# NSA and forgetting-attention scores: one head per half of the array and per PSUM bank, instead of zero-padded keys

## The chip, the cores and the metric

The kernel runs on one core of one Trainium2 chip. The metric is device time in microseconds from the first to the last instruction and what the launch puts around it, median of several runs. The kernel before takes 1178.83 us (three runs, 1178.04 to 1180.24).

## The reference, cut to what matters

One transformer layer over 256 tokens of 1024 features. A projection feeds three groups of heads of 64 features each: 8 NSA heads (four query heads share one of two key/value heads, g = 0 and 1), 4 forgetting heads and 4 stick-breaking heads. Then come an output projection, a layer norm, a mixture of 32 experts (top 4) and a second layer norm. The scores that the change touches are these:

```python
# NSA, selected and window branch: q of head (g, r) with the key of group g
s_s = einsum('bgrqd,bgqkd->bgrqk', qb, k_sel) * scale - slopes * dist_sel
s_w = einsum('bgrqd,bgkd->bgrqk', qb, k_win) * scale - slopes * dist_w
# forgetting heads: q and k of the same head
s = einsum('bhqd,bhkd->bhqk', qb, k) * scale + c[q] - c[k]
# each: masked softmax over k, then times the values
```

With 256 tokens, 4 blocks of 64 keys and a window of 512, selection and window keep every causal key, so each of these is plain causal attention with a bias. All arithmetic is fp32.

## The kernel before, in words

Everything is written out by hand for five engines, with semaphores. Each engine runs its list in order; nothing is scheduled automatically.

**Stages.** The token features are transposed and projected (24 projections, `project(0..23)`, lines 780 to 806); attention runs in ten units; the output projection, layer norm, router and gather follow; then 32 experts are streamed, 12 MB of weights each, through two gate/up slots and one down slot; a last layer norm ends it.

**Attention units.** `units` (line 287) lists eight NSA units (selected and window for r = 0 to 3) and two forgetting units. A unit is a pair of heads, whose 64 features lie in partitions 0 to 63 and 64 to 127 of one tile. A unit goes through: `scores(u)` on TensorE into banks 2 and 3; `ttr(u)` on VectorE (line 1374: adds the bias, takes row maxima, writes to SBUF); `exps(u)` on ScalarE; `scale(u)` on VectorE; `transposes(u)` on TensorE into banks 4 and 5; `pta(u)`/`ptb(u)`, copies by ScalarE and VectorE; `values(u)` on TensorE.

**Order of TensorE.** The loop `for t in range(NSA + 3)` issues in round t: `scores(t)`, `transposes(t - 2)`, `values(t - 3)`, `project(12 + t)`, and in the last rounds the gate sums and gate rows of the forgetting heads. VectorE and ScalarE have loops of the same rounds. The stick-breaking and forgetting stage follows: `sb_scores(0)`, `project(22)`, `scores(8)`, `sb_scores(1)`, `project(23)`, `scores(9)`, `transposes(8)`, `sb_sums`, and so on. `scores(8)` waits until VectorE has taken the gate rows out of banks 2 and 3 (`fb_ok`); `scores(u)` waits for `ttr(u - 1)`, the reader of the same banks.

**How scores were made.** The key tiles `kzs`, `kzw` and `fkz` hold each key twice over: a copy for the first head with zeros in partitions 64 to 127, and one for the second head with zeros in 0 to 63. GpSimd clears the tiles at the start (line 459; ScalarE and VectorE wait for six clears, `zer`); ScalarE writes the two halves from PSUM with two instructions (lines 566 to 568). The matmul then contracts over all 128 partitions and streams both heads' keys: 2 x 128 columns for the first 128 queries into bank 2, 2 x 256 for the others into bank 3 (lines 848 and 849).

**Weights of the experts.** SyncE issues all loads. Five gate/up chunks and four down chunks of the first expert pair are issued when the attention and output projection are done with their memory (lines 385 to 397); later chunks are issued as TensorE finishes with the slots (`next_gu`, `next_dn`).

Of the kernel before, what the change touches and what calls it, by code (L numbers as in the profile page):

```python
# [13 lines left out]
P = 128  # L14
TOKENS = 256
TB = TOKENS // P
D = 1024
KT = D // P
DH = 64
# [26 lines left out]
V_SEL, V_WIN, V_GATE, V_FOX, V_F, V_SB, V_COLS = 0, 128, 256, 280, 536, 540, 796  # L46
# [6 lines left out]
def slope(head):  # L53
    return 2.0 ** (-8.0 * (head + 1) / 8)

def hybrid_layer(nc, x, w_in, b_in, pos_k, pos_v, w1_k, w2_k, w1_v, w2_v, g_out, w_out, ln1_g, ln1_b,
                 router_w, router_b, w_gu, b_gu, w_dn, b_dn, ln2_g, ln2_b, out):
    with ExitStack() as ctx:
# [3 lines left out]
        def sem(name):  # L63
            return ctx.enter_context(nc.semaphore(name))
# [25 lines left out]
        def carver(region):  # L90
            at = [0]

            def take(cols, **shape):
                a = region[:, at[0]:at[0] + cols]
                at[0] += cols
                if shape:
                    names = " ".join(shape)
                    a = a.rearrange(f"p ({names}) -> p {names}", **shape)
                return a
            return take  # L100
# [8 lines left out]
        take = carver(S2[:, :])  # L109
# [6 lines left out]
        take = carver(S2[:, KT * TOKENS:])  # L116
# [4 lines left out]
        take = carver(S2[:, :])  # L121
# [17 lines left out]
        sel = take(2 * SLOTS, e=2, s=SLOTS)  # L139
# [5 lines left out]
        take = carver(K[:, :])  # L145
# [26 lines left out]
        take = carver(reg_b)  # L172
        QUARTER = GU // GU_CHUNKS
        qn = take(4 * TOKENS, r=4, t=TOKENS)
        kzs = take(512, g=2, t=TOKENS)
        kzw = take(512, g=2, t=TOKENS)
        bV = take(V_COLS)
        kv2_at = 4 * TOKENS + 2 * 512 + V_COLS
        kv2 = [take(576, g=2, t=288) for _ in range(2)]
        take = carver(reg_b[:, QUARTER:])  # L180
        w1 = [take(2048, j=16, n=P) for _ in range(2)]
        kvp = [[take(288) for _ in range(2)] for _ in range(2)]
        fq = take(512, j=2, t=TOKENS)
        fkz = take(1024, j=2, h=2, t=TOKENS)
        bk = take(512, j=2, t=TOKENS)
        bqz = take(1024, j=2, h=2, t=TOKENS)
        V = take(TB * V_COLS, b=TB, c=V_COLS)
# [4 lines left out]
        take = carver(reg_b[:, QUARTER:QUARTER + 4096])  # L192
# [3 lines left out]
        take = carver(reg_b[:, QUARTER + 4096:QUARTER + 4096 + 4 * 288])  # L196
# [3 lines left out]
        take = carver(reg_b[:, kv2_at:QUARTER])  # L200
# [5 lines left out]
        take = carver(S2[:, 5888:])  # L206
# [8 lines left out]
        take = carver(reg_a[:, 0:GU // 2])  # L215
# [11 lines left out]
        take = take_b  # L227
# [16 lines left out]
        PB = [ctx.enter_context(nc.psum_tensor(f"PB{i}", [P, 512], F32)) for i in range(8)]  # L244
# [8 lines left out]
        s = {n: sem("s_" + n) for n in names}  # L253
# [188 lines left out]
        def _(pool):  # L442
# [13 lines left out]
                      allow_small_or_imprecise_dtypes=True).then_inc(s["tables"], 1)  # L456
            pool.iota(dist[:, P:384], [[1, 256]], base=-P, channel_multiplier=-1,
                      allow_small_or_imprecise_dtypes=True).then_inc(s["tables"], 1)
            for t in (kzs, kzw, fkz, bqz, kv2[0], kv2[1]):
                pool.memset(t, 0.0).then_inc(s["zer"], 1)  # L460

            link(pool.memset(le_ones, -1.0))
# [68 lines left out]
        def _(act):  # L531
# [11 lines left out]
                   .then_inc(s["xt_sb"], 1)  # L543

            act.wait_ge(s["kvp_ok"], 1)
            act.wait_ge(s["zer"], 6)

            def bias_copy(dst, src, name, p0, p1):
                return act.activation(dst, src, ACT.Identity, bias=cols[p0:p1, bcol[name]:bcol[name] + 1])

            def evict(n):
                name = outputs[n]
                if name not in by_act:
                    return
                act.wait_ge(s["proj"], n + 1)
                ps = bank_of(n)
                if name in ("kc", "vc"):
                    d = kv2[0 if name == "kc" else 1]
                    bias_copy(d[0:64, 0, 0:256], ps[0:64, 0:256], name, 0, 64)
                    bias_copy(d[64:128, 1, 0:255], ps[64:128, 1:256], name, 64, 128)  # L560
                    bias_copy(d[64:128, 0, 0:255], ps[0:64, 1:256], name, 0, 64)
                    bias_copy(d[0:64, 1, 0:256], ps[64:128, 0:256], name, 64, 128).then_inc(s["ev_act"], 1)
                elif name in ("bk0", "bk1"):
                    bias_copy(bk[:, int(name[-1]), :], ps[:, 0:256], name, 0, 128).then_inc(s["ev_act"], 1)
                else:
                    d = {"ks": kzs, "kw": kzw, "fk0": fkz[:, 0], "fk1": fkz[:, 1]}[name]
                    bias_copy(d[0:64, 0, :], ps[0:64, 0:256], name, 0, 64)
                    bias_copy(d[64:128, 1, :], ps[64:128, 0:256], name, 64, 128).then_inc(s["ev_act"], 1)

            for n in range(len(early)):  # L570
                evict(n)
# [190 lines left out]
        def _(pe):  # L762
            mm_, tr = pe.matmul, pe.transpose

            def mm(o, l, r, start, stop):
                return mm_(o, l, r, start=start, stop=stop, skip_group_check=True)  # L766
# [3 lines left out]
            for b4 in range(4):  # L770
                for k in (2 * b4, 2 * b4 + 1):
                    for b in range(TB):
                        ins = tr(PB[b4][:, (k % 2) * 256 + P * b:(k % 2) * 256 + P * b + P],
                                 x_sb[:, b, P * k:P * k + P], ident)
# [39 lines left out]
            for j in range(16):  # L814
                for kv in range(2):
                    t = kvp[kv][j // 8]
                    c = 36 * (j % 8) + 2 * (j // 8)
                    a = t[:, c:c + 32]
                    ins = mm(PB[4][32 * kv:32 * kv + 32, 0:P], a, w1[kv][:, j, :], j == 0, j == 15)
# [13 lines left out]
            for b in range(TB):  # L833
                for r in range(4):
                    ins = mm(PB[4][:, 128 * b + 32 * r:128 * b + 32 * r + 32], qn[:, r, P * b:P * b + P], kcz,
                             b == 0 and r == 0, True)
# [2 lines left out]

            def scores(u):  # L840
                kind, r = units[u]
                q, kz = {"sel": (qn, kzs), "win": (qn, kzw), "fox": (fq, fkz[:, r] if kind == "fox" else None)}[kind]
                if u >= 1:
                    pe.wait_ge(s["ttr"], u)
                if u == NSA:
                    pe.wait_ge(s["fb_ok"], 1)
                b0, b1 = PB[2], PB[3]
                mm(b0[:, 0:256], q[:, r, 0:P], kz[:, :, 0:P], True, True)
                mm(b1[:, :], q[:, r, P:256], kz[:, :, :], True, True).then_inc(s["sc"], 1)

            def transposes(u):
                pe.wait_ge(s["scaled"], u + 1)
# [49 lines left out]
            for t in range(NSA + 3):  # L902
                if t < NSA:
                    scores(t)
                if t == 1:

                    pe.wait_ge(s["pc"], 1)
                    for b in range(TB):
                        ins = tr(PB[5][:, P * b:P * b + P], Lc[:, P * b:P * b + P], ident)
# [97 lines left out]
            for b in range(TB):  # L1007
                for h in range(2):
# [3 lines left out]
                    for k in range(4):  # L1012
                        ins = tr(PB[x1t_bank(b, h)][:, P * k:P * k + P],
                                 x_sb[:, b, P * (4 * h + k):P * (4 * h + k) + P], ident)
# [7 lines left out]
                for k in range(KT):  # L1022
                    if k % 4 == 0:
                        pe.wait_ge(s["x1tsb"], 2 * b + k // 4 + 1)
                    q = 32 * (k % 4)
                    ins = mm(PB[b][q:q + 32, 0:P], rw[:, k, :], x1T[:, k, P * b:P * b + P], k < 4, k >= 4)
# [237 lines left out]
        def _(dve):  # L1264
# [16 lines left out]
            cp(cols, PB[7][:, 0:N_ROWS]).then_inc(s["kvp_ok"], 1)  # L1281
            dve.wait_ge(s["kvp_ok"], 1)
            dve.wait_ge(s["bv_ld"], 64)
            dve.wait_ge(s["zer"], 6)

            def evict(n):
                name = outputs[n]
# [21 lines left out]
            for kv in range(2):  # L1309
                even = kv2[kv].rearrange("p g (a j e) -> p g a j e", j=8, e=2)[:, :, :, :, 0]  # L1310
                for v in range(2):
                    c = 16 * kv + 8 * v
                    for g in range(2):
                        ins = tt(kvp[kv][v].rearrange("p (j a g) -> p g a j", j=8, g=2)[:, g], even[:, g],
                                 posT[:, c:c + 8].unsqueeze(1).broadcast_to([P, 18, 8]), ALU.add)
# [17 lines left out]
            for r in range(4):  # L1333
                for g in range(2):
                    ins = stt(cb[:, :, 2 * r + g, :], dc, slope(4 * g + r), cm, ALU.mult, ALU.add)
# [3 lines left out]
            for g in range(2):  # L1339
                ins = cp(hidV.rearrange("p (r g n) -> p r g n", r=4, g=2)[:, :, g, :],  # L1340
                         hidT[:, 32:64].rearrange("p (n g) -> p g n", g=2)[:, g, :].unsqueeze(1).broadcast_to([P, 4, 16]))
# [32 lines left out]
            def ttr(u):  # L1374
                kind, r = units[u]
                dve.wait_ge(s["sc"], u + 1)
                if u >= 3:
                    dve.wait_ge(s["pts"], 2 * (u - 2))
                l, m = L[u % 3], mx[u % 3]
                for c in range(4):  # L1380
                    qb, h = c // 2, c % 2
                    w = (P, 256)[qb]
                    src = PB[2 + qb][:, w * h:w * h + w]
                    tab = (fbias if kind == "fox" else alibi)[:, 2 * r + h, (0, P)[qb]:(P, 384)[qb]]
                    dst = l[:, 256 * qb + w * h:256 * qb + w * h + w]
                    ins = dve.tensor_tensor_reduce(dst, src, tab, 1.0, -3.0e38, ALU.add, ALU.max, m[:, c:c + 1])
                link(ins)
                ts(nmx[u % 3], m, -1.0, None, ALU.mult).then_inc(s["ttr"], 1)
# [56 lines left out]
            for h in range(4):  # L1445
                ps = PB[2 + h // 2][:, 256 * (h % 2):256 * (h % 2) + 256]
                stt(fbias[:, h, 0:P], ps[:, 0:P], ncq[:, 0, h:h + 1], causal[:, 0:P], ALU.subtract, ALU.add)
                ins = stt(fbias[:, h, P:384], ps, ncq[:, 1, h:h + 1], causal[:, P:384], ALU.subtract, ALU.add)
# [70 lines left out]
            def in_order(a):  # L1519
                return a.rearrange("p (q m) -> p q m", q=P)  # L1520
# [60 lines left out]
            for j in range(1, MAX_EXTRA):  # L1581
                dst = nx[:, 0:N_EXPERTS] if j == MAX_EXTRA - 1 else n_sum[j % 2]
                ins = stt(dst, count, float(SLOTS + XSLOTS * j), n_sum[(j - 1) % 2], ALU.is_gt, ALU.add)
# [3 lines left out]
            for b in range(TB):  # L1587
# [5 lines left out]
                ins = cp(wts[:, 0:N_EXPERTS, b], lg[:, b, :])  # L1593
# [26 lines left out]
            for e in range(2):  # L1620
                for b in range(TB):
                    ins = ts(ohw[:, b, 64 * e:64 * e + 64], iota_s, posm[:, e, b:b + 1], wts[:, e, b:b + 1],
                             ALU.is_equal, ALU.mult)
# [114 lines left out]
            for b in range(TB):  # L1738
                for h in range(2):
                    c = slice(512 * h, 512 * h + 512)  # L1740
                    ins = stt(in_order(yf[:, b, c]), by_rows(x_sb[:, b, c]), ALPHA, in_order(PB[2 * b + h][:, :]), ALU.mult,  # L1741
                              ALU.add)
# [34 lines left out]
```

## Time and profile before

| | |
|---|---|
| median of 3 runs | 1178.83 us (1178.04 to 1180.24) |
| profiled execution | 1177.09 us, span 1174.9 us |
| mean granted TensorE clock | 0.973 of 2.4 GHz |
| PE busy, matmul / weight load | 1070.8 us (91%) / 461.1 us (39%) |
| DVE, ACT, POOL busy | 290.6, 147.7, 29.2 us |
| HBM read | 424.91 MB, mean 363 GB/s |

The span of the profiled execution lies within its 1177.09 us; the other 2.2 us are around it. Shares of busy time over the whole span say little here, since the first 200 us (projections, attention, router) and the rest (experts) have different limits. The rows below are therefore taken from stretches of time. PE is TensorE's matmuls, PEld its weight loads, DVE VectorE, ACT ScalarE, POOL GpSimd, SPq SyncE's queue of DMA issues. All matmuls that go through the helper `mm` stand under its line, L766.

### The profile page before, as it was taken

What the parts mean: (1) busy time and instruction counts of PE and PEld (TensorE: products, weight loads), DVE (VectorE), ACT (ScalarE), POOL (GpSimd) and SP (SyncE); (2) the same over time, 40 slices, a digit from 0 to 9 for tenths busy, and PEclk for the clock granted to TensorE, in tenths of its full rate; (3) what the DMA queues carried; (4) which work ended last, traced back from release to release, by engine and by line L of the source; (5) the groups of instructions that cost most, each with busy time, mean ns of one, the idle gap of its engine ahead of it and who ended that gap; (6) DMA issues with size and microseconds to landing.
All of it is one profiled execution on the core that took longest, in us unless ns stands there. A gap on an engine that the chain in (4) does not pass through costs nothing.

```text
span 1174.9 us, 14685 instructions
## 1 busy us (share of the span) xinstructions
PE 1070.8 (91%) x5364; PEld 461.1 (39%) x5365; DVE 290.6 (25%) x770; ACT 147.7 (13%) x313; POOL 29.2 (2%) x54
## 2 busy tenths in 40 slices
PE   7999898788999999999999879999999999999984
PEld 6777544332343433323232323434343333333331
DVE  2354654221212121221212212121212121212224
ACT  2043511110010111101010100101010100010100
POOL 3001300000000000000000000000000000000000
PEclk9999997888999999999999989999999999999997
DMA  9723439829999999999999989999999999999980
GB/s 310 269 88 72 184 153 399 343 90 377 426 427 426 427 426 426 427 426 427 426 426 426 426 351 423 426 426 427 426 427 426 427 427 428 424 427 424 426 337 36
DMA packets 48980, 426.32 MB, mean 363 GB/s; under 512 B 5033, under 2 KB 8922, under 8 KB 16154
## 3 DMA queue, kind: packets, MB, share of 16 engines
q1 hardware_dynamic: 48378, 425.37, 87.6%
q10 hardware_dynamic: 576, 0.61, 0.2%
q8 instruction: 16, 0.26, 0.1%
q14 instruction: 10, 0.08, 0.0%
HBM read 424.91 MB, written 1.05 MB: 363 GB/s over the span
## 4 chain that ended last, share of the span: by engine, by line
PE 59%; DMA 29%; DVE 9%; issue 2%; SPq 1%; ACT 1%; DVEq 0%
PE PB L766 57%; DMA WB<-in_w_down_dram 28%; DVE S L1632 2%; DVE S L1633 2%; DVE S L1635 1%; DVE S L1638 1%; PE PB L1123 1%; DMA WB<-in_w_in_dram 1%; DVE S L1530 0%; DVE K L1513 0%; DVE S L1741 0%; DVE S L1496 0%; SPq L330 0%; DVE WB L1415 0%; DVE S L1658 0%
## 5 line engine op out<-in xcount | busy, mean ns | idle before, releaser
L766 PE MATMUL PB<-WB,S 128*64 128x512 f32 (+5 forms) x3456 | 758.4, 595 | 30.8 <-DMA WB<-in_w_down_dram 21.4
L766 PEld LDWEIGHTS PB<-WB,S 128*64 128x64 f32 (+2 forms) x3456 | 255.6, 140 | 513.6 <-issue 440.2
L1632 DVE TENSOR_SCALAR S<-PB 128x512 f32<-128x512 f32 (+1 forms) x34 | 35.5, 1045 | 478.6 <-PE PB L766 478.6
L766 PE MATMUL PB<-S 32*64 32x512 f32 (+5 forms) x464 | 108.1, 586 | 3.2 <-ACT S L700 1.4
L1676 DVE COPY S<-PB 64x512 f32<-64x512 f32 x32 | 21.9, 684 | 264.9 <-PE PB L766 264.9
L704 ACT ACTIVATE S<-S 128x512 f32<-128x512 f32 x32 | 20.2, 630 | 473.0 <-DVE S L1632 473.0
L766 PE MATMUL PB<-S,X 128*128 128x128 f32 x512 | 66.1, 284 | 1.0 <-DVE S L1574 1.0
L766 PEld LDWEIGHTS PB<-S,X 128*128 128x128 f32 x512 | 61.8, 198 | 13.3 <-issue 12.2
L766 PE MATMUL PB<-S,WB 128*128 128x256 f32 (+2 forms) x336 | 60.2, 377 | 1.0 <-ACT S L542 0.5
L766 PEld LDWEIGHTS PB<-S 32*64 32x64 f32 (+5 forms) x464 | 33.1, 147 | 65.2 <-issue 58.0
L766 PEld LDWEIGHTS PB<-S,WB 128*128 128x128 f32 (+1 forms) x336 | 46.5, 170 | 12.3 <-issue 2.1
L720 ACT ACTIVATE S<-PB 64x512 f32<-64x512 f32 x32 | 19.0, 594 | 255.0 <-PE PB L766 255.0
L766 PE MATMUL PB<-WB 128*32 128x128 f32 (+8 forms) x276 | 45.9, 353 | 4.4 <-DVE WB L1461 2.8
L1123 PE MATMUL PB<-K,S 128*128 128x128 f32 x128 | 21.4, 290 | 24.6 <-DVE S L1638 24.6
L766 PEld LDWEIGHTS PB<-WB 128*64 128x64 f32 (+2 forms) x276 | 29.4, 152 | 16.4 <-issue 12.2
L1633 DVE TENSOR_SCALAR S<-PB 128x512 f32<-128x512 f32 (+1 forms) x34 | 35.8, 1053 | 0.1
L1123 PEld LDWEIGHTS PB<-K,S 128*128 128x128 f32 x128 | 13.8, 143 | 41.2 <-DVE S L1638 36.3
L520 POOL TENSOR_TENSOR K<-K 128x1 f32<-128x1 f32 x4 | 3.9, 984 | 997.4 <-DVE K L1526 997.4
L708 ACT ACTIVATE S<-PB 128x512 f32<-128x512 f32 x32 | 19.1, 597 | 66.0 <-PE PB L1123 66.0
L1635 DVE SCALAR_TENSOR_TENSOR S<-S 128x512 f32<-128x512 f32 (+1 forms) x34 | 23.5, 691 | 1.2
L1638 DVE TENSOR_TENSOR S<-S 128x512 f32<-128x512 f32 (+1 forms) x34 | 23.5, 691 | 1.2
L668 ACT ACTIVATE S<-PB 128x512 f32<-128x512 f32 x32 | 19.1, 597 | 15.2 <-PE PB L766 15.2
(208 smaller groups left out, 345.9 us busy)
## 6 DMA issues: line engine op xcount, KB each, us to landing
WB<-in_w_gate_up_dram SPq DMA_DIRECT2D x128, 2048.0 KB, 23.9
WB<-in_w_down_dram SPq DMA_DIRECT2D x128, 1024.0 KB, 21.7
WB<-in_w_in_dram SPq DMA_DIRECT2D x3, 2048.0 KB, 15.8
WB<-in_w_in_dram SPq DMA_DIRECT2D x1, 2144.0 KB, 10.9
WB<-in_w_in_dram SPq DMA_DIRECT2D x2, 1024.0 KB, 10.6
WB<-in_w_out_dram SPq DMA_DIRECT2D x2, 1024.0 KB, 9.7
WB<-in_w_out_dram SPq DMA_DIRECT2D x1, 2048.0 KB, 7.9
WB<-in_w_in_dram SPq DMA_DIRECT2D x1, 1040.0 KB, 12.7
```

Source lines behind the costliest of these rows:

```text
L520: pool.tensor_tensor(st[:, o + 2:o + 3], st[:, o + 1:o + 2], half[:, 0:1], ALU.pow).then_inc(s["lnp"], 1)
L668: act.activation(xg[:, 4 * h:4 * h + 4, :].rearrange("p k s -> p (k s)"), PB[bank][:, :], ACT.Copy)\
L704: act.activation(act_sb, gt, ACT.Sigmoid, scale=SWIGLU_ALPHA).then_inc(s["sig"], 1)
L708: act.activation(actT[:, :, :].rearrange("p c s -> p (c s)"), PB[bank][:, :], ACT.Copy)\
L720: act.activation(ysb[64 * e:64 * e + 64, 1, :], PB[7][64:128, :], ACT.Copy).then_inc(s["ysb_ok"], 1)
L766: return mm_(o, l, r, start=start, stop=stop, skip_group_check=True)
L1123: ins = tr(PB[5][:, P * c:P * c + P], act_sb[:, P * c:P * c + P], ident)
L1632: ts(by_rows(g), in_order(gate), LIMIT, None, ALU.min).then_inc(s[g_ok], 1)
L1633: ts(by_rows(u), in_order(up), LIMIT, -LIMIT, ALU.min, ALU.max).then_inc(s[clip], 1)
L1635: stt(u, u, 1.0, g, ALU.add, ALU.mult).then_inc(s[upg], 1)
L1638: tt(a, u, a, ALU.mult).then_inc(s[done], 1)
L1676: cp(ysb[64 * e:64 * e + 64, 0, :], PB[7][0:64, :]).then_inc(s["ysb_dv"], 1)
```

## The change

The keys are kept once, unpadded (`ks`, `kw`, `fk`). `scores(u)` issues four matmuls instead of two. Each contracts over the 64 partitions of one head only: weights `q[d, ...]` and moving `k[d, ...]` with `d` = partitions 0 to 63 for the first head and 64 to 127 for the second. The first head's scores go to bank 2, the second's to bank 3; within a bank the first 128 queries (128 keys) take columns 0 to 127, the others (256 keys) columns 128 to 383. `ttr` reads from the new places. ScalarE evicts each of `ks`, `kw`, `fk0`, `fk1` with one instruction over 128 partitions instead of two over 64. GpSimd no longer clears the three key tiles, and `zer` counts to 3. Tiles behind the keys move up in memory.

```diff
-        kzs = take(512, g=2, t=TOKENS)
-        kzw = take(512, g=2, t=TOKENS)
+        ks = take(TOKENS)
+        kw = take(TOKENS)
...
-        fkz = take(1024, j=2, h=2, t=TOKENS)
+        fk = take(512, j=2, t=TOKENS)
...
-            for t in (kzs, kzw, fkz, bqz, kv2[0], kv2[1]):
+            for t in (bqz, kv2[0], kv2[1]):
                 pool.memset(t, 0.0).then_inc(s["zer"], 1)
...
-                    d = {"ks": kzs, "kw": kzw, "fk0": fkz[:, 0], "fk1": fkz[:, 1]}[name]
-                    bias_copy(d[0:64, 0, :], ps[0:64, 0:256], name, 0, 64)
-                    bias_copy(d[64:128, 1, :], ps[64:128, 0:256], name, 64, 128).then_inc(s["ev_act"], 1)
+                    d = {"ks": ks, "kw": kw, "fk0": fk[:, 0], "fk1": fk[:, 1], "bk0": bk[:, 0], "bk1": bk[:, 1]}[name]
+                    bias_copy(d, ps[:, 0:256], name, 0, 128).then_inc(s["ev_act"], 1)
...
-                b0, b1 = PB[2], PB[3]
-                mm(b0[:, 0:256], q[:, r, 0:P], kz[:, :, 0:P], True, True)
-                mm(b1[:, :], q[:, r, P:256], kz[:, :, :], True, True).then_inc(s["sc"], 1)
+
+                for b in range(TB):
+                    for h in range(2):
+                        d = slice(DH * h, DH * h + DH)
+                        ins = mm(PB[2 + h][:, P * b:P * b + P + P * b], q[d, r, P * b:P * b + P], k[d, 0:P + P * b],
+                                 b == 0, True)
+                ins.then_inc(s["sc"], 1)
...
-                    src = PB[2 + qb][:, w * h:w * h + w]
+                    src = PB[2 + h][:, P * qb:P * qb + w]
```

TensorE in round 3 of the loop, from the projection of round 2 to the first value matmuls. PB2 and PB3 hold scores, PB4 and PB5 transposed probabilities, PB6 outputs; S2 holds the projections' input. Before:

```order
L766 MATMUL PB0<-S2,WB 128x256 x8
L766 MATMUL PB2<-WB 128x256
L766 MATMUL PB3<-WB 128x512
L861 MATMUL PB4<-K,WB 128x128
L862 MATMUL PB4<-K,WB 128x128
```

and now:

```order
L763 MATMUL PB0<-S2,WB 128x256 x8
L763 MATMUL PB2<-WB 128x128
L763 MATMUL PB3<-WB 128x128
L763 MATMUL PB2<-WB 128x256
L763 MATMUL PB3<-WB 128x256
L862 MATMUL PB4<-K,WB 128x128
L863 MATMUL PB4<-K,WB 128x128
```

Two matmuls of 768 columns in all have become four of 768 columns in all, with 64 partitions each; their neighbours are the same.

ScalarE's evictions of the two key projections among the early ones, between those of the compressed keys and the first work on the compression. PB0 and PB1 hold the projections. Before:

```order
L549 ACTIVATE WB<-PB0,WB 64x256 x2
L549 ACTIVATE WB<-PB1,WB 64x256 x2
L574 ACTIVATE S2<-S2 64x128
```

and now:

```order
L549 ACTIVATE WB<-PB0,WB 128x256
L549 ACTIVATE WB<-PB1,WB 128x256
L571 ACTIVATE S2<-S2 64x128
```

Two instructions over half the partitions are one over all of them; nothing else moves on this engine.

## Rows read from the trace of the kernel before

**Rows 1.** The page: granted TensorE clock and DMA share, in tenths, 40 slices.
```profile
PEclk9999997888999999999999989999999999999997
DMA  9723439829999999999999989999999999999980
```
**Rows 2.** The chain that ended last, in order of time: start, us, what.
```profile
43.78 15.51 PE PB L766 x110
...
109.60 8.80 PE PB L766 x50
...
133.84 0.97 DVE WB L1460
...
135.94 6.00 PE PB L766 x20
```
**Rows 3.** Timeline, PE, round 3: start, us, engine, line, rows*columns, shape, count.
```profile
68.20 1.45 PE L766 MATMUL PB<-WB 128*128 128x256 f32 x4
69.49 0.27 PE L861 MATMUL PB<-K,WB 128*128 128x128 f32 x1
...
70.04 0.27 PE L863 MATMUL PB<-K,WB 128*128 128x128 f32 x1
70.24 0.88 PE L766 MATMUL PB<-WB 128*64 128x256 f32 x8
71.05 3.72 PE L766 MATMUL PB<-S,WB 128*128 128x256 f32 x16
74.61 1.45 PE L766 MATMUL PB<-WB 128*128 128x256 f32 x4
```
**Rows 4.** Timeline of PE, cut after the first projection pass of that round.
```profile
71.05 0.48 PE L766 MATMUL PB<-S,WB 128*128 128x256 f32 x1
```
**Rows 5.** Groups by shape, PE, 53 to 130 us: busy us, mean ns.
```profile
L766 PE MATMUL PB<-S,WB 128*128 128x256 f32 x128 | 29.5, 383 | 0.0
```
**Rows 6.** Timeline of PE: 64-row matmuls after an expert's overflow block.
```profile
278.51 1.99 PE L766 MATMUL PB<-S 64*128 64x512 f32 x8 [0.71 <-ACT S L700]
```
**Rows 7.** Timeline of weight loads in that stretch.
```profile
279.04 0.19 PEld L766 LDWEIGHTS PB<-S 64*128 64x128 f32 x2 [0.24 <-issue]
```
**Rows 8.** Timeline of PE, second stage: scores(8) with sb_scores(1), then scores(9).
```profile
124.92 2.82 PE L766 MATMUL PB<-WB 128*128 128x256 f32 x8 [1.58 <-DVE WB L1448]
...
131.02 1.45 PE L766 MATMUL PB<-WB 128*128 128x256 f32 x4
```
**Rows 9.** Timeline of DVE in that stage.
```profile
125.14 0.68 DVE L1455 COPY WB<-PB 128x512 f32<-128x512 f32 x1
125.74 0.41 DVE L1296 TENSOR_TENSOR WB<-PB,WB 128x256 f32<-128x256 f32 x1
126.48 0.29 DVE L1386 CUSTOM_DVE_ANT_0 WB<-PB,WB 128x128 f32<-128x128 f32 x1 [0.33 <-PE PB L766]
...
132.51 0.29 DVE L1386 CUSTOM_DVE_ANT_0 WB<-PB,WB 128x128 f32<-128x128 f32 x1 [0.66 <-PE PB L766]
```
**Rows 10.** Timeline of ACT in that stage.
```profile
127.98 0.40 ACT L585 ACTIVATE WB<-WB 128x128 f32<-128x128 f32 x1 [0.40 <-DVE WB L1388]
...
132.77 1.58 ACT L635 ACTIVATE WB<-WB 128x768 f32<-128x768 f32 x2
```
**Rows 11.** One stretch: us, busy of PE, PEld, DVE, ACT, POOL; clock, DMA, GB/s.
```profile
135.60:139.00 3.40, 3.06 (x5) 1.85 (x6) 3.33 (x9) 2.28 (x10) 0.00 (x0) 0.50 1.04 420
```
**Rows 12.** Timeline: GpSimd's six clears, and an eviction of keys by ScalarE.
```profile
3.33 3.81 POOL L460 MEMSET WB<- 128x512 f32 x6
...
14.19 1.91 ACT L549 ACTIVATE WB<-PB,WB 64x256 f32<-64x256 f32 x4 [3.90 <-PE PB L766]
...
25.21 0.95 ACT L549 ACTIVATE WB<-PB,WB 64x256 f32<-64x256 f32 x2 [2.50 <-PE PB L766]
```
**Rows 13.** Timeline of SyncE's DMA issues, 120 to 300 us.
```profile
174.59 1.81 SPq L352 DMA_DIRECT2D WB<-in_w_down_dram  x4
...
260.54 6.30 SPq L347 DMA_DIRECT2D WB<-in_w_gate_up_dram  x4
```

More of the change, by code:

```diff
@@ L174, in hybrid_layer @@
         qn = take(4 * TOKENS, r=4, t=TOKENS)
-        kzs = take(512, g=2, t=TOKENS)
-        kzw = take(512, g=2, t=TOKENS)
+        ks = take(TOKENS)
+        kw = take(TOKENS)
         bV = take(V_COLS)
-        kv2_at = 4 * TOKENS + 2 * 512 + V_COLS
+        kv2_at = 4 * TOKENS + 2 * TOKENS + V_COLS
         kv2 = [take(576, g=2, t=288) for _ in range(2)]
@@ L545, in _ @@
             act.wait_ge(s["kvp_ok"], 1)
-            act.wait_ge(s["zer"], 6)
+            act.wait_ge(s["zer"], 3)
             def bias_copy(dst, src, name, p0, p1):
@@ L562, in evict @@
                     bias_copy(d[0:64, 1, 0:256], ps[64:128, 0:256], name, 64, 128).then_inc(s["ev_act"], 1)
-                elif name in ("bk0", "bk1"):
-                    bias_copy(bk[:, int(name[-1]), :], ps[:, 0:256], name, 0, 128).then_inc(s["ev_act"], 1)
-                else:
-                    d = {"ks": kzs, "kw": kzw, "fk0": fkz[:, 0], "fk1": fkz[:, 1]}[name]
-                    bias_copy(d[0:64, 0, :], ps[0:64, 0:256], name, 0, 64)
-                    bias_copy(d[64:128, 1, :], ps[64:128, 0:256], name, 64, 128).then_inc(s["ev_act"], 1)
+                else:
+                    d = {"ks": ks, "kw": kw, "fk0": fk[:, 0], "fk1": fk[:, 1], "bk0": bk[:, 0], "bk1": bk[:, 1]}[name]
+                    bias_copy(d, ps[:, 0:256], name, 0, 128).then_inc(s["ev_act"], 1)
             for n in range(len(early)):
@@ L841, in scores @@
                 kind, r = units[u]
-                q, kz = {"sel": (qn, kzs), "win": (qn, kzw), "fox": (fq, fkz[:, r] if kind == "fox" else None)}[kind]
+                q, k = {"sel": (qn, ks), "win": (qn, kw), "fox": (fq, fk[:, r % 2])}[kind]
                 if u >= 1:
@@ L1283, in _ @@
             dve.wait_ge(s["bv_ld"], 64)
-            dve.wait_ge(s["zer"], 6)
+            dve.wait_ge(s["zer"], 3)
             def evict(n):
```

## The prediction

> **What bounds the kernel now.** I read the page first, then the chain of waits in order of time, then timelines of single rounds. In the slices the DMA engines are at nine tenths or more from the tenth slice almost to the end, and at two to four tenths in the third to sixth (59 to 176 us): the experts keep them full, the attention does not [rows 1]. So the question is what bounds the attention, and whether time won there reaches the end.
>
> In the chain the stretch from 43.78 to 118 us belongs to PE almost without a break (110 instructions in 15.51 us at its start, 50 in 8.80 us near its end) [rows 2]. A timeline of one round shows why: scores start at 68.20, transposes follow at 69.49, values at 70.24, the projection at 71.05, the next scores at 74.61, each as soon as the one before allows [rows 3]. Inside a round PE waits for nobody; VectorE and ScalarE wait for PE. Time taken off PE in these rounds is therefore time off the path.
>
> Then VectorE enters. scores(8) start at 124.92 after 1.58 us of idle time that VectorE's forgetting bias ends [rows 8], and from 133.84 to 135.94 VectorE's softplus is on the chain before PE goes on [rows 2]. There the gain must be followed wait by wait.
>
> **The change part by part.**
>
> *Scores of an NSA unit, on PE.* Before: two matmuls, four passes, 69.49 - 68.20 = 1.29 us until the transposes start [rows 3], for 2 x (256 + 512) = 1536 columns. Now each head has its own 64 partitions: two passes of 128 columns and two of 256. A pass of 128 columns takes (70.04 - 69.49)/5 = 0.11 us; one of 256 takes 0.216: sixteen in 74.61 - 71.05 = 3.56 us, less 0.10 (below) [rows 3]. One head costs 2 x 0.11 + 2 x 0.216 = 0.65 us. Do the two heads run beside each other? The trace has that shape once: eight passes of 64 rows and 512 columns, alternating between the halves and writing to different banks, took 1.99 us [rows 6]. On the whole array 4096 columns would take 4096/1536 x 1.29 = 3.44 us, so the halves do overlap. I take 0.65 us for both heads.
>
> *The change of shape.* Scores used the same 128*128 shape as the projection before them and the transposes behind. Now a unit changes shape twice. The trace prices such a change at the values: from the last transpose at 70.04 to the values at 70.24 is 0.20 us where 0.11 is usual, so 0.09 us is lost [rows 3]. Then a weight load has nothing to hide behind: the first projection pass after the values lasts 0.48 us [rows 4] against a mean of 0.383 [rows 5], 0.10 us more for a load of 128 columns, which is what scores and transposes load as well. So 0.19 us a change, 0.38 us a unit.
>
> Net: 1.29 - 0.65 - 0.38 = 0.26 us a unit, and 8 x 0.26 = 2.1 us in the rounds. Both ends of what the trace leaves open: if the change of shape cost nothing, 0.64 a unit, 5.1 us; if the halves did not overlap, 0.65 + 0.65 + 0.38 = 1.68 us, a loss of 0.39 a unit, 3.1 us. I take 2.1, since it is next to the rows both for the overlap and for the change of shape.
>
> The Trainium skill, page "TensorEngine Tiling (Array Packing)", section "Overview" (Theoretical Speedup), gives up to 2x for a contraction of at most 64; by that figure alone the estimate would be the 5.1 us end. The same page's "Key Properties" says that a change of tiling mode drains the engine; by that rule, the trace agrees, with its 0.09 us.
>
> *Second stage.* scores(8) still start when VectorE frees the banks, at 124.92. Their last pass starts 0.10 + 0.22 + 0.216 us later, and the scores are out some 0.42 us after that (a 256-column pass of 0.383 and the signal), at 125.87 instead of 126.48; but VectorE is in another eviction until 126.15 [rows 9], so ttr(8) gains only 0.32. ScalarE's exponentials waited 0.40 us for that ttr [rows 10], so they and all of ScalarE's list up to the logarithms move up by 0.32; the first of the two logarithms, 132.77 + 0.79 = 133.56, ends at 133.24. On PE, sb_scores(1) need scores(8) done and VectorE's copy, 125.14 + 0.68 = 125.82 [rows 9]; they start streaming near 125.98 instead of 126.28 (124.92 + 0.07 + 1.29). That 0.30 passes through project(23) to scores(9), whose results come a further 0.44 earlier (0.64 less streaming, 0.19 for the change of shape), so ttr(9) starts at 131.77 rather than 132.51 and ends at 133.10. What is late next is the logarithm: softplus starts at 133.28 instead of 133.84. So this stage gives 0.56 us, and sb_sums on PE go from 135.94 to 135.38. Both ends: nothing (softplus held by ScalarE entirely) to 0.9 (0.30 + 0.64).
>
> *Evictions and clears.* Four pairs of half-height instructions on ScalarE (0.95 us a pair) become four single ones, but PE is not waiting: the pair at 25.21 runs inside the projection of 128x152 columns that is already under way. The six clears end at 7.14, long before the first eviction at 14.19 [rows 12]. Both cost and give nothing; if that cover were gone, four times half of 0.95, or 1.9 us, would be the gain. ttr does the same work on other banks: nothing.
>
> *Does it reach the end?* All weight loads of the first experts are issued behind PE's events; the last ones of the first set go out at 174.59 [rows 13], when the output projection is done. In 240 to 260 us DMA stands still, its buffers full, and starts again at 260.54 when PE frees the first gate/up chunks [rows 13]; from there the stream runs nearly full [rows 1]. So the stream's start hangs on PE, and 2.1 + 0.56 = 2.7 us go through to the end.
>
> **Sum.** The profiled execution: 1177.09 - 2.7 = 1174.4 us. It is 1.7 us below the median of 1178.83; I take the same difference for both kernels and predict 1178.83 - 2.7 = 1176.1 us. The three runs span 2.2 us, nearly the forecast gain.
>
> **Rivals.**
> 1. *The change of shape is cheaper, or more waits shorten.* The price of 0.19 comes from 64-column weights on one side; if it were half, a unit gains 0.45 and the sum is 3.6 + 0.6 = 4.2 us: 1174.6 us. For: ScalarE and VectorE get scores 0.44 us earlier. Against: PE, not they, holds the rounds.
> 2. *The clock takes it back.* From 135.6 to 139.0 the clock was at 0.50 (1.2 GHz) after some three us, before 135.94, in which PE had almost nothing to do [rows 2, 11]; slices 7 to 10 show more such stretches [rows 1]. The change moves PE's idle times and shortens its work; one more stretch of 3.4 us at half clock costs 1.7 us of the gain: 1178.83 - 2.7 + 1.7 = 1177.8 us, no measurable change. For: idle times stay where they are while work shrinks. Against: the idle stretch before 135.94 stays about as long (both its ends move).
> 3. *Weight loads don't hide within a half.* Then three further loads of 0.10 us lie open in every unit, 0.26 - 0.30 = -0.04, and the sum is about 0.3 lost in the rounds and as much won behind: 1178.8 us. Against: in the 64-row matmuls loads start at 279.04, when passes are still running [rows 7], and eight passes in 1.99 us leave no room. The Trainium skill, "TensorE: Matmul & The Clock Gate", section "Part 3: Packing small matmuls - row/col tiling", says that loads overlap running matmuls only where the row group differs; by that rule this rival would hold, and the trace disagrees (1.99 us).
> 4. *Slower: the halves run one after the other.* Place: every scores(u). Price: 0.39 us in each of eight rounds, and about 0.45 us in the second stage, where scores(9) come later: 3.1 + 0.5 = 3.6 us, 1182.4 us. It decides as soon as a unit takes over 1.29 us on PE, overlap included. For: the passes here are 128 and 256 columns, not the 512 of rows 6, and a head's two passes are issued together. Against: the same partitions, banks and alternation as in rows 6.
>
> **How the numbers follow.** The forecast 0.61, rival 1 0.13, rival 2 0.16, rival 3 0.04, rival 4 0.06. What tells faster from no change is about 0.2%, 2.4 us here, close to the forecast itself. Of the forecast's own spread (1.5 to 3.6 us and the runs' noise) a little over half lies beyond it: 0.35; with rival 1 faster is 0.48. Slower is rival 4 and a tail of rival 2: 0.08. The same is 0.44. The range from 1173.3 (5.5 us gained: no price for the change of shape) to 1179.3 (rivals 2 and 3 with noise) leaves out rival 4 and a little on either side.
>
> **What would show it.** Right: scores to transposes about 1.03 us instead of 1.29 in each round (0.09 of it before the scores' start), ttr starting about 0.44 us earlier after the end of the projection, the softplus of the stick-breaking heads 2.7 us earlier on the clock, and the first restart of gate/up loads near 257.9. Wrong: a unit's eight passes one after another (rival 4), or loads that stand between passes (rival 3); rounds shorter by 0.2 to 0.3 us and yet the end unmoved (rival 2, or a wait behind the attention that is not tied to PE).

## The result, and the profile after

The changed kernel takes 1170.39 us (median of four runs, 1170.01 to 1172.83) against 1178.52 us for the kernel before (four runs, 1178.04 to 1180.24): a ratio of 0.9934, with a 95% interval of 0.9915 to 0.9953, or 5.5 to 10.0 us gained. The prediction was 1176.1 us, with a range of 1173.3 to 1179.3: the sign was right, the gain about three times as large as forecast.

The execution profiled after took 1172.83 us with a span of 1170.2 us. It is the slowest of its four, while the 1177.09 us of the profiled execution before lie below all four timed runs of that kernel, so the two traces differ by less than the medians: 4.7 us in their spans. In the changed kernel the helper `mm` stands at L763, and most other lines have moved by one to three. Below, L is a line of kernel.py, and a row's bracket gives the idle time before it and what ended it.

The page after, clock and DMA share in the 40 slices, answering to [rows 1]:

```profile
PEclk9999897988999999999999989999999999999997
DMA  9723439939999999999999989999999999999980
```

The picture by slices is almost the same: the clock of slice 5 is lower and that of slice 8 higher by a digit, and DMA in slices 8 and 9 higher by one. What the change did shows only in stretches.

Round 3 on PE after (start, us, engine, line, rows*columns, shape, count), answering to [rows 3]:

```profile
68.88 0.93 PE L763 MATMUL PB<-WB 64*128 64x128 f32 x8
69.74 0.33 PE L862 MATMUL PB<-K,WB 128*128 128x128 f32 x1
69.91 0.27 PE L863 MATMUL PB<-K,WB 128*128 128x128 f32 x1
...
70.54 0.88 PE L763 MATMUL PB<-WB 128*64 128x256 f32 x8
71.35 3.72 PE L763 MATMUL PB<-S,WB 128*128 128x256 f32 x16
75.00 0.93 PE L763 MATMUL PB<-WB 64*128 64x128 f32 x8
```

From scores to transposes it is 69.74 - 68.88 = 0.86 us, where it was 1.29, and the round to the next scores is 6.12 us, where it was 6.41. The eight passes of a unit are in one row of 0.93 us: the halves run side by side.

The second stage on PE after, answering to [rows 8] and to the `sb_sums` row of [rows 2]:

```profile
124.07 2.52 PE L763 MATMUL PB<-WB 64*128 64x128 f32 x12 [1.57 <-DVE WB L1449]
...
129.98 0.93 PE L763 MATMUL PB<-WB 64*128 64x128 f32 x8
...
134.78 7.44 PE L763 MATMUL PB<-WB 128*128 128x512 f32 x20 [3.06 <-DVE WB L1462]
...
143.22 3.68 PE L763 MATMUL PB<-WB,S 128*128 128x512 f32 x8
```

The same place before, the sums and the first output projection:

```profile
135.94 6.00 PE L766 MATMUL PB<-WB 128*128 128x512 f32 x20 [2.80 <-DVE WB L1461]
...
142.94 3.68 PE L766 MATMUL PB<-WB,S 128*128 128x512 f32 x8
```

`sb_sums` start 1.16 us earlier, but the same twenty passes last 7.44 us instead of 6.00, and the output projection starts 0.28 us later than before. The granted clock says why. Columns: stretch, us, busy of PE, PEld, DVE, ACT, POOL; clock, DMA share, GB/s. It answers to [rows 11]:

```profile
133.90:140.70 6.80, 5.92 (x10) 3.44 (x11) 5.23 (x11) 3.86 (x11) 0.00 (x0) 0.50 1.06 416
140.70:147.50 6.80, 6.80 (x37) 3.78 (x36) 2.13 (x5) 1.97 (x4) 0.72 (x1) 1.00 0.63 270
```

The stretch at 0.50 (1.2 GHz) lasts 6.8 us, where it was 3.4, behind an idle time of PE of 3.06 us, where it was 2.80.

So far the path has gained next to nothing. The gain stands further on, at the first expert's down projection. PE before, from the transposes of the first expert's weights to its first down matmuls:

```profile
215.07 0.60 PE L1123 MATMUL PB<-K,S 128*128 128x128 f32 x4
215.50 0.38 PE L1128 MATMUL PB<-K,S 128*128 128x128 f32 x2
221.94 2.83 PE L766 MATMUL PB<-WB,S 128*64 128x512 f32 x6 [6.06 <-issue]
```

The same place after:

```profile
216.06 0.60 PE L1124 MATMUL PB<-K,S 128*128 128x128 f32 x4
216.49 0.38 PE L1129 MATMUL PB<-K,S 128*128 128x128 f32 x2
217.34 7.09 PE L763 MATMUL PB<-WB,S 128*64 128x512 f32 x32 [0.47 <-ACT S L705]
```

Before, PE stood still for 6.06 us with "issue" as the reason: it waited for nothing that the profile shows. After, it waits 0.47 us for ScalarE and goes on. The chain of waits of before has the same gap (start, us, what):

```profile
215.70 0.61 ACT S L708
216.31 5.63 issue
221.94 3.65 PE PB L766 x7
```

and after it is 0.04 us:

```profile
216.69 0.61 ACT S L705
217.30 0.04 issue
217.34 7.94 PE PB L763 x35
```

Between those matmuls stands `extra_blocks(0, ...)`: PE reads how many overflow blocks the first expert has, finds zero, and jumps over their code. The trace has that jump itself, as an instruction of PE's sequencer (PEldq) at the line of the `If`: count, duration in ns (shortest, median, longest), place. Before:

```profile
L1193 PEldq COMPARE_BRANCH  x1: 6784/6784/6784, 215.0 to 215.0; - x1
```

After:

```profile
L1194 PEldq COMPARE_BRANCH  x1: 365/365/365, 216.0 to 216.0; - x1
```

So the time goes by in the jump: 6.78 us before, 0.37 after. Before, it begins while the matmuls issued ahead of it still run, and ends at 221.77 us, just before PE goes on. The DMA queues name what moved meanwhile (queue: packets, MB, share). Before, 216 to 222 us:

```profile
q1 hardware_dynamic: 166, 2.46, 97.7%
q8 instruction: 1, 0.02, 1.4%
```

After, 211 to 217.5 us, the whole list of queues:

```profile
q1 hardware_dynamic: 181, 2.70, 97.7%
issues: line engine op xcount, KB each, median us to landing
```

In the gap of before a packet of instructions is loaded on queue q8, from 219.07 to 220.38 us, and PE goes on 1.6 us later; after, no packet of that queue moves between 209.1 and 219.9 us. The queue is TensorE's: with 176 instructions put at the head of TensorE's list (e2 and e3 below) its first packet comes at 5.5 us instead of 31.6.

The two traces, cut at the same events on PE:

| stretch | before, us | after, us | difference |
|---|---|---|---|
| start to scores(0) | 53.09 | 54.58 | +1.49 |
| scores(0) to scores(8) | 71.83 | 69.49 | -2.34 |
| scores(8) to sb_sums | 11.02 | 10.71 | -0.31 |
| sb_sums to output projection | 7.00 | 8.44 | +1.44 |
| to the first gate/up matmuls | 52.69 | 53.40 | +0.71 |
| to the first down matmuls | 26.31 | 20.72 | -5.59 |
| to the end | 953.0 | 952.9 | -0.1 |

The first row is no property of the change: the changed kernel, run again (e6 below), has scores(0) at 52.48. The fifth varies as well, from 51.8 to 53.4 us over the traces of all kernels below, with no side to either kind of scores. All of that variation lies in the 32 passes of the first gather, which take 5.17 to 6.79 us: 6.08 before at a granted clock of 0.61, 6.79 after at 0.54, and 5.17 in e2 at 0.73. So in this pair the clock takes back 1.44 us at the sums and 0.71 at the gather of the 2.65 us that the scores win, the second as it happened in this pair.

### The profile page after: what moved, and what is told of

It is laid out like the page before. It is cut to its first block, busy times and chain, and to the rows that moved or that the text cites. A ratio compares the mean times of both kernels' runs of the same rounds, so it can differ in the third digit from the quotient of the medians.

```text
span 1170.2 us, 14758 instructions
## 1 busy us (share of the span) xinstructions
PE 1071.5 (92%) x5404; PEld 459.8 (39%) x5405; DVE 291.3 (25%) x770; ACT 145.3 (12%) x309; POOL 27.7 (2%) x51
## 4 chain that ended last, share of the span: by engine, by line
PE 59%; DMA 28%; DVE 9%; ACT 1%; issue 1%; DVEq 0%; SPq 0%; ACTq 0%
PE PB L763 57%; DMA WB<-in_w_down_dram 28%; DVE S L1633 2%; DVE S L1634 2%; DVE S L1636 1%; DVE S L1639 1%; PE PB L1124 1%; DMA X<-in_x_dram 0%; DVE S L1531 0%; DVE K L1514 0%; DVE S L1742 0%; PE PB L770 0%; DVE S L1497 0%; PE PB L862 0%; DVE WB L1416 0%
## 5 line engine op out<-in xcount | busy, mean ns | idle before, releaser
L763 PE MATMUL PB<-WB,S 128*64 128x512 f32 (+5 forms) x3456 | 757.5, 596 | 25.6 <-DMA WB<-in_w_down_dram 21.8
L763 PEld LDWEIGHTS PB<-WB,S 128*64 128x64 f32 (+2 forms) x3456 | 254.4, 140 | 508.6 <-issue 433.2
L763 PE MATMUL PB<-S 32*64 32x512 f32 (+5 forms) x464 | 108.1, 586 | 3.2 <-ACT S L697 1.4
L763 PE MATMUL PB<-S,X 128*128 128x128 f32 x512 | 66.8, 286 | 1.0 <-DVE S L1575 1.0
L763 PEld LDWEIGHTS PB<-S,X 128*128 128x128 f32 x512 | 62.5, 200 | 13.3 <-issue 12.2
L763 PE MATMUL PB<-S,WB 128*128 128x256 f32 (+2 forms) x336 | 61.9, 384 | 0.4 <-ACT S L542 0.4
L763 PEld LDWEIGHTS PB<-S 32*64 32x64 f32 (+5 forms) x464 | 33.1, 147 | 65.2 <-issue 58.0
L763 PEld LDWEIGHTS PB<-S,WB 128*128 128x128 f32 (+1 forms) x336 | 47.9, 174 | 11.8 <-issue 2.0
L763 PE MATMUL PB<-WB 128*64 128x256 f32 (+10 forms) x316 | 42.3, 341 | 4.7 <-DVE WB L1462 3.1
L763 PEld LDWEIGHTS PB<-WB 128*64 128x64 f32 (+3 forms) x316 | 27.9, 158 | 19.2 <-issue 15.4
```

## The experiments

The theory after the result: two things happened. The scores gave what was forecast and lost over half of it again to the clock before the end of the sums. Its rival: the gain belongs to the scores themselves, through some wait behind them. Of instruction loading the Trainium skill, page "Runtime: NRT & Kernel Launch", section "Instruction fetch mechanics", says that code comes in blocks of 16 KiB, 256 instructions, fetched one after another, and that a taken branch to a place outside the pages held has to wait for a fetch. The traces agree as far as they reach (one instruction packet in the gap of 6.06 us; 16 packets of 0.26 MB in all, 16 KB each); the page gives no time for such a wait.

**e1, the old scores with 80 instructions more.** Twenty one-element matmuls at the start of PE's list; of the kernel before, only the order of the two waits around them is changed.

```diff
+            pe.wait_ge(s["cst"], 1)
+            for _ in range(20):
+                mm(PB[6][0:1, 0:1], ident[:, 0:1], ident[:, 0:1], True, True)
             pe.wait_ge(s["x_in"], 16)
-            pe.wait_ge(s["cst"], 1)
```

> The kernel before with 20 one-element fp32 matmuls (80 instructions of TensorE, weight loads and passes, as many as the change adds) put at the start of TensorE's list, where it waits for x until 6.2 us. Theory (code place): most of the 8.1 us comes from TensorE's code moving by 80 instructions, so that the 5.6 us stall before the first expert's down matmuls, during which the before trace shows a 16 KB instruction load, is gone: about 1173 us, 5.5 under before, and no such stall near 216 us in the trace. Rival (scores): the whole gain is the score matmuls' and the clock's: about 1178.5 us, stall still there.

Measured: 1171.54 us (six runs, 1169.76 to 1173.25), 0.9947 [0.9927, 0.9967] of the kernel before. PE at the place of the gap:

```profile
215.85 0.38 PE L1130 MATMUL PB<-K,S 128*128 128x128 f32 x2
216.70 7.52 PE L766 MATMUL PB<-WB,S 128*64 128x512 f32 x34 [0.47 <-ACT S L708]
```

Without touching a score, 80 idle instructions give 6.8 us. That is most of the change's gain, and the gap is gone; the jump lasts 0.37 us. The rival falls.

**e2, the new scores with 176 more.** The same loop with 44 matmuls, in the changed kernel: with its own 80 it has 256 more than before.

```diff
+            for _ in range(44):
```

> The changed kernel with 44 such matmuls (176 instructions, in all 256 more than before, which is 16 KB at 64 bytes each) at the same place. Theory (code place, pieces of 16 KB): the code stands in its pieces as before, the stall returns, about 1175.8 us (before minus the 2.7 us of the forecast). Rival (scores): 1170.4 us, no stall. If the pads themselves (a warmer TensorE) gave the gain, 1170 or less.

Measured: 1175.14 us (twelve runs, 1171.25 to 1179.70), 0.9973 [0.9956, 0.9989]. The gap is back, and the jump lasts 5.94 us:

```profile
215.08 0.38 PE L1131 MATMUL PB<-K,S 128*128 128x128 f32 x2
220.68 3.68 PE L763 MATMUL PB<-WB,S 128*64 128x512 f32 x8 [5.22 <-issue]
```

**e3, the old scores with 176 more.** The same loop in the kernel before.

> The kernel before with 44 such matmuls (176 instructions). Theory (code place): a third place of the code in its pieces; whether the stall is there is read from the trace, and the time is 1173 us without it, 1178.5 with it, nothing between. Rival (scores): 1178.5 us.

Measured: 1178.81 us (twelve runs, 1174.37 to 1182.81), 1.0017 [0.9999, 1.0036]. The first gap is gone here too, and yet the time is that of before. The trace has two other gaps. One is in the first pass of the expert loop, the other at the end:

```profile
297.04 0.38 PE L1130 MATMUL PB<-K,S 128*128 128x128 f32 x2
297.26 1.02 PE L766 MATMUL PB<-S 128*128 128x512 f32 x2
303.80 1.12 PE L766 MATMUL PB<-WB,S 128*64 128x512 f32 x2 [5.52 <-issue]
...
1143.16 7.07 PE L766 MATMUL PB<-WB,S 128*64 128x512 f32 x22 [3.57 <-issue]
```

At the first PE jumps over the third expert's overflow block (the jump lasts 6.17 us), at the second over the last expert's (3.71 us); in both an instruction packet is loaded. So the gap doesn't belong to one expert but to a jump, and the place of the code decides which jump it is. That the target's piece is not there yet fits all four gaps; which piece a packet holds, no trace names.

**e4, the new scores head by head.** Both matmuls of one head, then both of the other, instead of alternating.

```diff
-                for b in range(TB):
-                    for h in range(2):
+                for h in range(2):
+                    for b in range(TB):
```

> The changed kernel with the four score matmuls issued head by head (both of the first head, then both of the second) instead of alternating. Theory: the halves take work from queues of their own, at least four passes deep as the value matmuls of before show, so the order of issue is of no account: 1170.4 us, 0.86 us from scores to transposes. Rival: the overlap hangs on alternation; then 0.65 us more in each of eight rounds, about 1175.5 us.

Measured: 1172.46 us (seven runs, 1167.31 to 1172.95), 0.9942 [0.9922, 0.9963]. Its round 3:

```profile
68.85 0.93 PE L763 MATMUL PB<-WB 64*128 64x128 f32 x8
69.71 0.33 PE L862 MATMUL PB<-K,WB 128*128 128x128 f32 x1
```

Again 0.86 us: the halves overlap in whichever order the heads are issued, and scores(0) to scores(8) take 69.55 us. The order does not matter here. The median is 2 us above the expected 1170.4, with runs that overlap those of the changed kernel, and 0.9 above e1 beside it, the old scores at the same place of the code.

**e5, the old scores without the block that is jumped over.** PE's call for the first expert is taken out.

```diff
-            extra_blocks(0, 1, 0, "ct_sb", 1, 0)
```

> The kernel before, in which TensorE's code for the overflow slots of the first expert (an If over a loop; the count of that expert is zero, so nothing of it runs) is left out. Theory (instruction load): the stall is TensorE waiting for code behind a jump that it has not yet loaded; without the block there is no jump and the code is read in order: no 5.6 us gap before the first down matmuls, about 1172.7 us, unless a later jump now falls badly. Rival: the gap has another cause (a weight load, a register, a semaphore): it stays, 1178.3 us.

Measured: 1171.07 us (six runs, 1167.35 to 1171.74), 0.9929 [0.9905, 0.9954]. Where the gap was:

```profile
218.03 0.38 PE L1128 MATMUL PB<-K,S 128*128 128x128 f32 x2
218.88 5.37 PE L766 MATMUL PB<-WB,S 128*64 128x512 f32 x24 [0.47 <-ACT S L708]
```

With no jump there is no gap. Taken alone this would not tell the jump from the place, since it also moves all code behind it; with e1 to e3 and the jump's own duration it does fit. The gain of 7.2 us isn't all the gap's: in this trace the rest, from the first down matmuls on, is 948.8 us instead of 953.0, and from 240 to 280 us its clock is 0.91 instead of 0.83.

**e6, the changed kernel again, and e8, e1 again,** on one chip with e5 and e7, so that the two scores stand side by side at the same place of the code.

> The changed kernel itself, timed beside the next run on the same chip, so that both have their code in the same place. Theory (the forecast's size of 2.7 us for the scores, code alike): 2 to 3 us under the old scores with 80 instructions more, if the clock does not take part of it back. Rival (the clock, rival 2 of the prediction): the stretch before the stick-breaking sums falls to half clock for 6.8 instead of 3.4 us and 1.4 us of it is lost: 1 to 1.5 us under. No difference would say that nothing of the scores' gain arrives.

> The kernel before with 20 one-element matmuls (80 instructions) at the start of TensorE's list, again, beside the changed kernel: 1171.5 us, no stall. The difference to the changed kernel is what the scores alone give, see there.

Measured: the new scores 1169.93 us (seven runs, 1164.64 to 1175.01), 0.9923 [0.9897, 0.9949]; the old ones 1171.42 us (six runs, 1168.51 to 1173.27), 0.9936 [0.9912, 0.9961]. The difference of 1.5 us is within the runs' spread, and e4 against e1 had the other sign, so the times do not settle what the scores alone give at this place: the 18 runs of new scores there (the changed kernel, e4, e6) have a median of 1170.3 us, the 12 of old ones (e1, e8) 1171.5. The traces start level (scores(0) at 52.48 and 52.43) and part by 2.3 us until scores(8) (69.50 and 71.82 us after scores(0)); the first gate/up matmuls are at 194.52 and 195.69, 1.2 us apart. So half of what the rounds win is lost again between, where the clock's row above lies: from `sb_sums` to the output projection it is 8.44 us in e6 and 7.19 in e8.

**e7, the changed kernel with the idle time before the sums filled.** Six matmuls (24 instructions) into a bank that is free there, behind `transposes(NSA)`; their result is not read.

```diff
+            for _ in range(6):
+                mm(PB[0][:, 0:256], ident, x_sb[:, 0, 0:256], True, True)
```

> The changed kernel with six more matmuls of 128x256 (12 passes, 2.6 us) of x and the identity into a bank that the next matmuls overwrite, in TensorE's idle 3 us before the stick-breaking sums. Theory (clock): TensorE's clock stays at 1.0 through the sums, which then take about 5.7 instead of 8.45 us up to the first output projection: about 2.5 us under the changed kernel, 1168 us. Rival: the clock falls for another reason or the sums are held by VectorE: 1170.4 us or, with the idle time used up, a little more.

Measured: 1168.57 us (six runs, 1165.13 to 1170.34), 0.9912 [0.9887, 0.9938]. PE from the filling on:

```profile
129.60 2.76 PE L763 MATMUL PB<-X,K 128*128 128x256 f32 x12
132.74 4.72 PE L763 MATMUL PB<-WB 128*128 128x512 f32 x20 [0.39 <-DVE WB L1464]
...
138.47 3.68 PE L763 MATMUL PB<-WB,S 128*128 128x512 f32 x8
```

and the clock over the same stretch:

```profile
131.00:136.00 5.00, 4.61 (x17) 2.74 (x16) 4.80 (x10) 3.96 (x11) 0.00 (x0) 1.00 1.03 409
```

The sums last 4.72 us at full clock instead of 7.44, and from their start to the output projection it is 5.73 us instead of 8.44. In the median it is 1.4 us below e6, with overlapping runs, so the stretch is shown and the gain at the end is not. The filling moves the code behind it by another 24 instructions; no jump in this trace lasts over 0.4 us. The lowest median of all kernels here is this one's.

The two causes, by medians (the kernel before ran beside each group at 1178.3):

| place of TensorE's later code | old scores | new scores |
|---|---|---|
| as before, or 256 further | 1178.3 | 1175.1 |
| 80 further | 1171.4 to 1171.5 | 1169.9 to 1172.5 |

Down a column the place is worth 6.8 to 6.9 us with the old scores and 2.7 to 5.2 with the new. Along the first row the scores are worth 3.2 us, clear of noise (1.3 to 5.2 by e2's interval); along the second 1.3 with all runs pooled, not clear of it. Up to 0.8 of the 3.2 may be the gap itself, 5.22 us in e2 and 6.06 before.

## Why the prediction was wrong

**Scores in the rounds: right.** Forecast 0.26 us a unit and 2.1 in eight rounds; measured 2.34, and 2.3 in every other pair (69.5 to 69.6 us in all five traces of new scores, 71.8 in all five of old ones). A change of shape cost about what the rows for the values said: the drain of 0.09 us is there, the open weight load was 0.11 us into the scores and 0.06 out of them (0.10 forecast for each).

**Second stage: direction right, size too large.** Forecast 0.56, measured 0.31. PE frees scores(8) for `ttr` as forecast, 0.40 us earlier counted from their start (0.32 forecast). But the small VectorE row that turns row maxima into ScalarE's bias lasts 0.47 us where it lasted 0.17, in every trace of the new scores, and 0.17 in every one of the old. After:

```profile
126.46 0.47 DVE L1389 TENSOR_SCALAR WB<-WB 128x4 f32<-128x4 f32 x1
```

Before:

```profile
127.72 0.17 DVE L1388 TENSOR_SCALAR WB<-WB 128x4 f32<-128x4 f32 x1
```

ScalarE's exponentials behind it therefore gain 0.11 us instead of 0.32. What held that row was not tried. The waits that follow were the forecast ones: softplus now waits 0.32 us for the logarithm. The two parts together give 2.65 us against a forecast of 2.7, but that they agree so well is luck: one is 0.2 too small, the other 0.25 too large.

**Evictions and clears: right.** The pairs of half-height evictions are single ones of 0.47 us, and PE does not wait for them. A few tenths ahead of scores(0) could not be seen, since its start varies from 52.4 to 55.0 us over the traces.

**The clock: rival 2, held at 0.16, happened beside the forecast.** One more stretch of 3.4 us at 0.50 was priced at 1.7 us; 1.44 was lost. The reason against it, that the idle time keeps its length because both ends move, failed: from scores(8) on PE's work before the wait shrank by 0.57 us (8.22 to 7.65), the whole stretch by only 0.31, so the idle time grew from 2.80 to 3.06 us. In every trace of the new scores without filling the low stretch there is 6.8 us, in every one of the old scores 3.4. e7 shows that without most of the idle time the clock stays at 1.00; that the 0.26 us more are what made the low stretch longer was not tried.

**Does it reach the end: the step that failed.** It said that 2.7 us go through to the end, and so took all that stands between the attention and the experts as moved but otherwise the same. The twenty matmuls more were priced by what they do on the array alone. As code they were not free: they moved the code behind them, and the jump over the first expert's empty block, 6.78 us long before, took 0.37. This is the missing term: 5.6 us in the pair of traces, 6.8 to 6.9 in the medians of the old scores. The trace of before showed the gap in its chain, 5.63 us of "issue" at 216.31, and the prediction passed over it: the change touches no line near it, and a gap with no releaser has no obvious owner. The other part of the step was right: what PE wins ahead of the first down matmuls reaches the end one for one, 953.0 and 952.9 us, through the stream's start as the prediction said. The first restart of gate/up loads, forecast near 257.9 us, comes at 253.85, where it was 260.54. It is not exact for every trace: the same rest is 952.7 to 952.9 us in e1, e2, e4, e6 and e8, but 955.1 in e3 with its two later gaps, 948.8 in e5 and 951.4 in e7.

**The sum.** Forecast -2.7. At the same place of the code the scores give 1.3 to 3.2 us by medians, the smaller not clear of noise; that fits the forecast's mechanism and rival 2 together. The rest of the 8.1 us is the code's place. Rivals 1, 3 and 4 did not occur: the change of shape did not come at half its price (a unit gained 0.29 us, where rival 1 needs 0.45), no loads stood between the passes, and the halves did not run one after the other.

## What to carry to other kernels

Before pricing a change, look through the chain for stretches of "issue" with no releaser, above all at jumps, and read how long the jump itself lasts: a change that adds or removes instructions anywhere ahead on that engine can make them vanish or come up at the next jump, and a gain or loss so found says nothing of the change itself. To tell the two apart, give the old kernel the same number of idle instructions and compare at the same place. And where work ahead of a wait gets shorter, ask whether the idle time grows and what clock the engine has behind it; filling the idle time with matmuls that nobody reads gave back 2.7 us of that stretch here, though its gain at the end was not clear of noise.

## What the runs showed of the hardware

A jump of TensorE over a block whose count was zero cost nothing visible in seven of the traces at the first expert and 5.2 to 6.1 us of idle time in two, those with the later code at its first place and 256 instructions further; in e3 it cost 5.52 and 3.57 us at two later jumps instead. Those four compare-and-branch instructions last 3.7 to 6.8 us, all others of the ten traces at most 0.46. In the gap of before the 16 KB packet itself takes 1.3 us and starts only 4.1 us after the jump began. It shares the time with a weight stream that keeps the DMA engines at 98%; whether that stream is why the wait is so long was not tried. The Trainium skill's page named above, in the same section, calls the crossing of a 16 KiB boundary mostly hidden. The traces agree (16 packets are loaded in either kernel, and the issue waits of the trace after add up to 0.5 us); the jumps above are the other case, for which the section names a wait.

Passes of 64 rows in different halves overlapped whether issued alternating or head by head (0.86 us from scores to transposes in both).
